# A transformer block on eight cores: who splits the weights, and where the relu is squared

## The chip, the cores and the metric

One Trainium2 chip, 8 cores, one program on all of them. The time is the device time of the slowest core in microseconds (us). Lower is better.

## What is computed

One block of a streaming encoder for 1024 tokens of 1024 channels in float32, with 16 meta tokens ahead of them:

```python
h = layer_norm(concat(meta_tokens, x))
p = h @ W_in                                   # 4864 columns: q f i g | q k v | gate_A gate_B
A = hgrn2(p)                                   # gated linear recurrence, chunks of 64
B = sliding_window_attention(p)                # grouped heads, sinks, window of 128
m = sigmoid(gate_A) * (A @ W_pa) + sigmoid(gate_B) * (B @ W_pb)
h = layer_norm(alpha * h + m @ W_o)
h = layer_norm(alpha * h + relu(h @ W_up)**2 @ W_down)      # W_up 1024 x 4096, W_down 4096 x 1024
return h[:, 16:]
```

## The kernel before

Each core computes 128 tokens of its own and, for the recurrence, the forget and input projections of all tokens before them. No core talks to another. So every core reads all weights.

**Weights.** They come in granules of 128 x 1024 float32 (512 KB), numbered 0 to 117 in the order in which TensorE first needs them. There are 12 slots. For full precision each operand of a product is cut in two: a rounded high part and the low part that is left. For a granule this takes a transfer (SyncE's queue, L382), a rounding copy on ScalarE (`w_hi`, L823, called by `w_high(upto)`), and a subtraction `w_lo = w_raw - w_hi`, written over `w_raw`: the split. VectorE does 88 splits (L1086, `w_low(upto)`), GpSimd the 30 whose numbers stand in `LO_POOL` (L1554, `split(upto)`). TensorE then runs three matmuls of 512 columns for each 128 rows of weights (high x high, low x high, high x low; `product`, L458), six for a granule. When a granule is done its slot is free for the one twelve places later.

**Order.** Each engine's queue is written out by hand, and the engines meet by semaphores only. `w_high(n)` and `w_low(n)` mean: all granules below n that are not yet done. TensorE waits for a granule with `lo_sem(g)`, which names VectorE's or GpSimd's semaphore.

**The stages.** First the projections of own tokens, then one tile after another of earlier tokens through the recurrence, with the attention between them (up to about 200 us). Then, with granule numbers:

- gates 2 and 3 (granules 30 to 37), of which `gate(n)` on VectorE (L1369) adds the bias and frees a PSUM bank for `pb{n}`, and ScalarE's `gate(n)` takes the sigmoid. `whole_state` (L1171, L1176) makes the recurrence's state; its first input comes from the transposes on L544 that follow gate 2, and TensorE reads the state inside gate 3 (`recurrence_outputs`).
- the attention projection `pb0`, `pb1` (38 to 41) and the recurrent projection `pa0`, `pa1` (42 to 45). `gated_attention` (L1403) and `merged` (L1422, L1424) form m in two halves, which TensorE transposes (L544) and `merged_low` (L1428) splits.
- the output projection `wo` (46 to 53), then `residual_stats` (L1449, L1444, L1459, L1462), GpSimd's reciprocal square root (L1559, L1560), the scaling in three pieces (L1466, L1469), the transposes (L766), and `h1_low` (L1475).
- the feed-forward (54 to 117) in eight blocks b of 512 hidden channels: `up{b}` on TensorE (4 granules), `relu` on ScalarE (L1043, PSUM to SBUF), `squared` on VectorE (L1502, max(x, 0) times the relu), TensorE's transposes (L544), `u_high` on ScalarE and `u_low` on VectorE (L1507), `down{b}` (4 granules). TensorE's order is up(b+2), transposes of b+1, down(b).
- the second norm and the output.

Of the kernel before, what the change touches and what calls it, by code (L numbers as in the profile page):

```python
# [132 lines left out]
GATES = BLOCKS.index(("w_in", 0, 2, C_GATE, HALF))  # L133
MIX, FFN = BLOCKS.index(("w_proj_b", 0, 2, 0, HALF)), BLOCKS.index(("w_up", 0, 2, 0, HALF))

LO_POOL = [g for g in range(NG) if (g >= GATES and g % 4 == 3) or (MIX <= g < FFN + 4 and g % 2) or g == 9]


def build(nc, x_own, x_ext, x_prior, ln_emb_g, ln_emb_b, weights, b_gate, lb_logits, a_norm_g, sink, ln1_g, ln1_b,
# [140 lines left out]
    def sem(name):  # L280
# [12 lines left out]
    act_whi, dve_wlo, pool_wlo = (sem(n) for n in ("act_w_hi", "dve_w_lo", "pool_w_lo"))  # L293
# [15 lines left out]
    act_pqT, act_prob, act_es, act_PT, act_obT, act_gate, act_o, act_oaT, act_mT, act_h1T, act_ur, act_uT = (  # L309
        sem(n) for n in ("act_pqT", "act_prob", "act_sinkexp", "act_probT", "act_obT", "act_gate", "act_o", "act_oaT",  # L310
                         "act_mT", "act_h1T", "act_relu", "act_uT"))
# [21 lines left out]
    def lo_sem(g):  # L333
        return (pool_wlo, LO_POOL.index(g) + 1) if g in LO_POOL else (dve_wlo, g + 1 - sum(m < g for m in LO_POOL))
# [121 lines left out]
    def _(pe):  # L456
# [321 lines left out]
        def up(b):  # L778
# [5 lines left out]
            if b >= 2:  # L784
                pe.wait_ge(dve_us, b - 1)
# [3 lines left out]
        def transpose_u(b):  # L789
            pe.wait_ge(dve_us, b + 1)  # L790
# [27 lines left out]
    def _(act):  # L818
# [245 lines left out]
    def _(dve):  # L1064
# [15 lines left out]
        def w_low(upto):  # L1080

            for g in range(given[0], min(upto, NG)):
                if g not in LO_POOL:
                    dve.wait_ge(*hi_sem(g))
                    s = slot_of(g)
                    V.tensor_tensor(w_lo[:, s, :], w_raw[:, s, :], w_hi[:, s, :].bitcast(F32), ALU.subtract  # L1086
                                    ).then_inc(dve_wlo, 1)
# [286 lines left out]
        for j in range(2, PRIOR):  # L1374
# [43 lines left out]
        w_low(48)  # L1418
# [19 lines left out]
        def residual_stats(n, out, quarters, before, first, second):  # L1438
# [241 lines left out]
```

## Time and profile before

| what | value |
|---|---|
| median of 3 runs | 364.65 us (362.54 to 364.82) |
| the profiled execution, its own time | 364.66 us |
| its span on core 2, the slowest | 362.9 us |
| TensorE busy | 329.3 us (91%) |
| VectorE busy | 288.0 us (79%) |
| ScalarE busy | 205.0 us (56%) |
| GpSimd busy | 111.4 us (31%) |
| weight transfers | 118 of 512 KB, 7.1 us from issue to landing |

Engines are PE (TensorE, its matmuls), PEld (its weight loads), DVE (VectorE), ACT (ScalarE), POOL (GpSimd) and SP (SyncE). A busy share is a mean over stages with different limits: the last stage with many matmuls has a busy TensorE throughout, the one before it doesn't.

### The profile page before, as it was taken

How to read it: one execution, taken by the hardware profiler on the slowest of the kernel's cores; microseconds unless marked ns; L12 is line 12 of the kernel's file. 1: busy time of each engine (PE TensorE's matmuls, PEld its weight loads, DVE VectorE, ACT ScalarE, POOL GpSimd, SP SyncE). 2: the span in 40 equal slices, each digit the busy share in tenths (PEclk: the TensorE clock that was granted, in tenths of full speed). 3: DMA queues.
4: the chain of work that ended last, by engine and by line, in shares of the span. 5: the costliest groups of instructions: out<-in, count | busy, mean ns of one | idle time of the engine just before them, and what ended most of it. 6: DMA issues, size and time to landing. Idle time of an engine off the chain costs nothing.

```text
span 362.9 us, 4390 instructions; the slowest of 8 cores (355.9 to 362.9 us)
## 1 busy us (share of the span) xinstructions
PE 329.3 (91%) x1649; PEld 266.8 (74%) x1649; DVE 288.0 (79%) x344; ACT 205.0 (56%) x271; POOL 111.4 (31%) x74
## 2 busy tenths in 40 slices
PE   4598999989979999999999996876999999999991
PEld 4376558767868787878888884655888888888881
DVE  1788879998981858787316868897798998999985
ACT  1555766658441477555517986530667569657540
POOL 1013007900010001030202569763142364446221
PEclk9698999999998999999889889889888889898898
DMA  7998640545426100035999989656399999999911
GB/s 188 336 341 262 197 100 3 202 133 158 117 62 178 56 0 3 0 117 140 261 338 307 303 269 305 210 184 176 117 293 322 335 337 325 336 332 320 364 47 58
DMA packets 22628, 73.75 MB, mean 203 GB/s; under 512 B 4048, under 2 KB 4432, under 8 KB 22480
## 3 DMA queue, kind: packets, MB, share of 16 engines
q1 hardware_dynamic: 22608, 73.48, 63.8%
q8 instruction: 13, 0.21, 0.2%
q14 instruction: 7, 0.06, 0.1%
HBM read 72.39 MB, written 1.05 MB: 202 GB/s over the span
## 4 chain that ended last, share of the span: by engine, by line
PE 59%; DVE 24%; issue 5%; DMA 4%; POOL 3%; ACT 2%; SPq 2%; POOLq 0%; DVEq 0%
PE ps L458 56%; DVE w_lo L1086 5%; DMA w_raw<-in_weights 4%; DVE stats L1092 2%; PE ps L544 2%; DVE hT_lo L1123 2%; DVE xb L1099 2%; DVE ma L1424 1%; SPq L382 1%; POOL rstd L1560 1%; DVE fl L1140 1%; PE ps L538 1%; DVE kk L1147 1%; DVE sg L1133 1%; POOL w_lo L1554 1%
## 5 line engine op out<-in xcount | busy, mean ns | idle before, releaser
L1086 DVE TENSOR_TENSOR w_lo<-w_raw,w_hi 128x1024 fp32r<-128x1024 f32 x88 | 139.7, 1626 | 9.2 <-ACT w_hi L823 8.8
L823 ACT ACTIVATE w_hi<-w_raw 128x1024 fp32r<-128x1024 f32 x118 | 116.8, 1054 | 22.6 <-DMA w_raw<-in_weights 22.3
L458 PE MATMUL ps<-w_hi,hT_hi 128*128 128x512 f32 (+2 forms) x280 | 115.8, 413 | 5.5 <-ACT vwin L823 1.9
L1554 POOL TENSOR_TENSOR w_lo<-w_raw,w_hi 128x1024 fp32r<-128x1024 f32 x30 | 83.6, 2796 | 104.4 <-ACT w_hi L823 104.4
L458 PE MATMUL ps<-w_lo,hT_hi 128*128 128x512 f32 (+2 forms) x280 | 112.9, 403 | 0.0
L458 PE MATMUL ps<-w_hi,hT_lo 128*128 128x512 f32 (+2 forms) x280 | 112.5, 402 | 0.0
L458 PEld LDWEIGHTS ps<-w_hi,hT_hi 128*128 128x128 f32 (+1 forms) x280 | 54.7, 195 | 21.5 <-issue 6.3
L458 PEld LDWEIGHTS ps<-w_hi,hT_lo 128*128 128x128 f32 (+1 forms) x280 | 54.7, 195 | 13.0 <-issue 0.3
L458 PEld LDWEIGHTS ps<-w_lo,hT_hi 128*128 128x128 f32 (+1 forms) x280 | 54.8, 196 | 11.4 <-issue 0.3
L1559 POOL TENSOR_SCALAR rstd<-mv 128x1 f32<-128x1 f32 x11 | 3.8, 347 | 103.4 <-DVE mv L1094 83.6
L458 PE MATMUL ps<-w_hi,uT_hi 128*128 128x512 f32 (+1 forms) x68 | 27.7, 407 | 0.0
L458 PE MATMUL ps<-w_hi,uT_lo 128*128 128x512 f32 (+1 forms) x68 | 27.0, 398 | 0.0
L458 PE MATMUL ps<-w_lo,uT_hi 128*128 128x512 f32 (+1 forms) x68 | 27.0, 397 | 0.0
L823 ACT ACTIVATE hT_hi<-ps 128x1024 fp32r<-128x1024 f32 (+2 forms) x13 | 10.7, 826 | 25.1 <-PE ps L766 16.9
L1133 DVE TENSOR_TENSOR sg<-sg,omlrow 128x512 f32<-128x512 f32 (+1 forms) x8 | 5.5, 685 | 17.7 <-ACT sg L853 17.7
L1043 ACT ACTIVATE ur<-ps 128x512 f32<-128x512 f32 x8 | 4.8, 598 | 23.8 <-PE ps L458 23.8
L853 ACT ACTIVATE sg<-ps 128x512 f32<-128x512 f32 (+1 forms) x8 | 4.8, 596 | 23.0 <-PE ps L458 22.9
L1099 DVE SCALAR_TENSOR_TENSOR xb<-xb,mv,lng 128x1024 f32<-128x1024 f32 x8 | 12.9, 1608 | 4.7 <-POOL rstd L1560 4.7
L458 PEld LDWEIGHTS ps<-w_hi,uT_lo 128*128 128x128 f32 x68 | 13.8, 202 | 2.6
L458 PEld LDWEIGHTS ps<-w_hi,uT_hi 128*128 128x128 f32 x68 | 13.8, 203 | 2.3
L458 PEld LDWEIGHTS ps<-w_lo,uT_hi 128*128 128x128 f32 x68 | 13.8, 203 | 2.3
L538 PE MATMUL ps<-ident,xb 128*128 128x128 f32 x72 | 10.7, 294 | 3.9 <-DVE xb L1195 3.3
(216 smaller groups left out, 413.5 us busy)
## 6 DMA issues: line engine op xcount, KB each, us to landing
w_raw<-in_weights SPq DMA_DIRECT2D x118, 512.0 KB, 7.1
xb<-in_x_prior SPq DMA_DIRECT2D x7, 512.0 KB, 6.5
gates<-in_b_gate SPq DMA_DIRECT2D x1, 1024.0 KB, 6.3
lng<-in_ln_g SPq DMA_DIRECT2D x2, 512.0 KB, 9.0
lnb<-in_ln_b SPq DMA_DIRECT2D x2, 512.0 KB, 9.9
xb<-in_x_own SPq DMA_DIRECT2D x2, 256.0 KB, 3.5
lng<-in_ln_emb_g SPq DMA_DIRECT2D x1, 512.0 KB, 8.2
lnb<-in_ln_emb_b SPq DMA_DIRECT2D x1, 512.0 KB, 9.0
```

Source lines behind the costliest of these rows:

```text
L458: return nc.tensor.matmul(o, lhsT, rhs, start=start, stop=stop, skip_group_check=True)
L538: last = nc.tensor.transpose(ps[:, 2 + k // 4, P * (k % 4):P * (k % 4 + 1)], xb[:, i % 3, P * k:P * (k + 1)], ident[:, :])
L544: last = nc.tensor.transpose(ps[0:rows, bank, P * h:P * (h + 1)], src(h), ident[:, :])
L823: return fn(dst, src, ACT.Copy)
L853: fn(sg[0:rows, :], ps[0:rows, U[name] % 2, :], ACT.Sigmoid).then_inc(act_unit, 1)
L1043: fn(ur[:, b % 2, :], ps[:, b % 2, :], ACT.Relu).then_inc(act_ur, 1)
L1086: V.tensor_tensor(w_lo[:, s, :], w_raw[:, s, :], w_hi[:, s, :].bitcast(F32), ALU.subtract).then_inc(dve_wlo, 1)
L1092: ins = V.bn_stats(stats[:, i % 2, half, :], halves[half])
L1099: link(V.scalar_tensor_tensor(tile, tile, mv[:, i % 2, 0:1], g, ALU.subtract, ALU.mult))
L1123: V.tensor_tensor(hT_lo[:, s, :, :].rearrange("p k n -> p (k n)"), ps[:, 2:4, :].rearrange("p b n -> p (b n)"), hT_hi[:, s, :, :].rearrang ...
L1133: link(V.tensor_tensor(sg[0:rows, :], sg[0:rows, :], omlrow[0:rows, :], ALU.mult))
L1554: G.tensor_tensor(w_lo[:, s, :], w_raw[:, s, :], w_hi[:, s, :].bitcast(F32), ALU.subtract).then_inc(pool_wlo, 1)
```

## The change

GpSimd splits no weights any more: `LO_POOL`, its semaphore and `split` are gone, and VectorE's `w_low` takes every granule. The squared relu is made on ScalarE, by a Relu from PSUM into `ur` and a Square from `ur` into `us`, both in SBUF; TensorE waits for ScalarE's semaphores there. VectorE's order is changed in three places: `whole_state` stands ahead of the splits below 38 and of gate 2, the fourth gate behind the splits below 44; the splits around the merges are placed anew; and granule 55 is split between the two halves of the first residual.

```diff
-LO_POOL = [g for g in range(NG) if (g >= GATES and g % 4 == 3) or (MIX <= g < FFN + 4 and g % 2) or g == 9]
...
     def lo_sem(g):
-        return (pool_wlo, LO_POOL.index(g) + 1) if g in LO_POOL else (dve_wlo, g + 1 - sum(m < g for m in LO_POOL))
+        return dve_wlo, g + 1
...
             if b >= 2:
-                pe.wait_ge(dve_us, b - 1)
+                pe.wait_ge(act_ur, b - 1)
...
         def transpose_u(b):
-            pe.wait_ge(dve_us, b + 1)
+            pe.wait_ge(act_us, b + 1)
...
-        def relu(b):
+        def squared_relu(b):
             unit_done(act, f"up{b}")
             if b >= 2:
-                act.wait_ge(dve_us, b - 1)
+                act.wait_ge(pe_uT, b - 1)
             fn(ur[:, b % 2, :], ps[:, b % 2, :], ACT.Relu).then_inc(act_ur, 1)
+            act.wait_ge(act_ur, b + 1)
+            fn(us[:, b % 2, :], ur[:, b % 2, :], ACT.Square).then_inc(act_us, 1)
...
+        w_low(36)
+        whole_state()
         w_low(38)
         gate(2)
-        whole_state()
-
-        w_low(42)
+
+        w_low(44)
         gate(3)
-        w_low(44)
...
         w_low(46)
         gated_attention(1)
-        w_low(48)
+        w_low(49)
...
         merged(0)
+        w_low(50)
         merged_low(0)
         merged(1)
-        w_low(53)
+        w_low(51)
         merged_low(1)
-        w_low(58)
+        w_low(55)
...
-        residual_stats(n1, res, 1, "wo10", "wo01", "wo11")
+        residual_stats(n1, res, 1, "wo10", "wo01", "wo11", lambda: w_low(56))
...
-        w_low(64)
-        squared(0)
         w_low(68)
-        squared(1)
         u_low(0)
         for b in range(2, NBLK):
             w_low(UNITS[U[f"up{b}"]][1][-1] + 5)
-            squared(b)
             u_low(b - 1)
...
-                if g in LO_POOL:
-                    pool.wait_ge(*hi_sem(g))
-                    G.tensor_tensor(w_lo[:, s, :], w_raw[:, s, :], w_hi[:, s, :].bitcast(F32), ALU.subtract
-                                    ).then_inc(pool_wlo, 1)
```

VectorE's queue from the splits ahead of gate 2 to the second gated attention (`gates` is a gate, `etot` and `S_100` the state, `mb` a gated attention), before:

```order
L1086 TENSOR_TENSOR w_lo<-w_raw,w_hi 128x1024 x5
L1369 TENSOR_TENSOR gates<-ps,gates 128x512
L1171 COPY etot<-ps 128x4
L1176 SCALAR_TENSOR_TENSOR S_100<-S_100,etot,ps 128x128 x4
L1086 TENSOR_TENSOR w_lo<-w_raw,w_hi 128x1024 x2
L1369 TENSOR_TENSOR gates<-ps,gates 128x512
L1086 TENSOR_TENSOR w_lo<-w_raw,w_hi 128x1024
L1409 SCALAR_TENSOR_TENSOR o_gated<-ps,orms,gg 128x128 x4
L1403 TENSOR_TENSOR mb<-ps,gates 128x512
L1414 TENSOR_TENSOR oaT_lo<-ps,oaT_hi 128x512
L1086 TENSOR_TENSOR w_lo<-w_raw,w_hi 128x1024
L1403 TENSOR_TENSOR mb<-ps,gates 128x512
```

The same place after the change:

```order
L1083 TENSOR_TENSOR w_lo<-w_raw,w_hi 128x1024 x4
L1168 COPY etot<-ps 128x4
L1173 SCALAR_TENSOR_TENSOR S_100<-S_100,etot,ps 128x128 x4
L1083 TENSOR_TENSOR w_lo<-w_raw,w_hi 128x1024 x2
L1366 TENSOR_TENSOR gates<-ps,gates 128x512
L1083 TENSOR_TENSOR w_lo<-w_raw,w_hi 128x1024 x6
L1366 TENSOR_TENSOR gates<-ps,gates 128x512
L1406 SCALAR_TENSOR_TENSOR o_gated<-ps,orms,gg 128x128 x4
L1400 TENSOR_TENSOR mb<-ps,gates 128x512
L1411 TENSOR_TENSOR oaT_lo<-ps,oaT_hi 128x512
L1083 TENSOR_TENSOR w_lo<-w_raw,w_hi 128x1024 x2
L1400 TENSOR_TENSOR mb<-ps,gates 128x512
```

The state has moved ahead of two splits and gate 2, and six splits (38 to 43) instead of two stand between the last two gates.

VectorE's queue from the first merge (`ma`) to the first residual (`res`), before:

```order
L1422 TENSOR_TENSOR ma<-ps,gates 128x512
L1424 TENSOR_TENSOR ma<-ma,mb 128x512
L1428 TENSOR_TENSOR mT_lo<-ps,mT_hi 128x512
L1422 TENSOR_TENSOR ma<-ps,gates 128x512
L1424 TENSOR_TENSOR ma<-ma,mb 128x512
L1086 TENSOR_TENSOR w_lo<-w_raw,w_hi 128x1024 x3
L1428 TENSOR_TENSOR mT_lo<-ps,mT_hi 128x512
L1086 TENSOR_TENSOR w_lo<-w_raw,w_hi 128x1024 x2
L1449 SCALAR_TENSOR_TENSOR res<-res,ps 128x512 x2
```

The same place after the change:

```order
L1083 TENSOR_TENSOR w_lo<-w_raw,w_hi 128x1024 x3
L1419 TENSOR_TENSOR ma<-ps,gates 128x512
L1421 TENSOR_TENSOR ma<-ma,mb 128x512
L1083 TENSOR_TENSOR w_lo<-w_raw,w_hi 128x1024
L1425 TENSOR_TENSOR mT_lo<-ps,mT_hi 128x512
L1419 TENSOR_TENSOR ma<-ps,gates 128x512
L1421 TENSOR_TENSOR ma<-ma,mb 128x512
L1083 TENSOR_TENSOR w_lo<-w_raw,w_hi 128x1024
L1425 TENSOR_TENSOR mT_lo<-ps,mT_hi 128x512
L1083 TENSOR_TENSOR w_lo<-w_raw,w_hi 128x1024 x4
L1448 SCALAR_TENSOR_TENSOR res<-res,ps 128x512
L1083 TENSOR_TENSOR w_lo<-w_raw,w_hi 128x1024
```

Three splits (46 to 48) stand ahead of the first merge instead of one, one instead of three ahead of the second low part, and five around the first residual half instead of two ahead of both.

VectorE's queue from the low parts of the normalised rows (`hT_lo`) to the first low part of the feed-forward (`uT_lo`), before:

```order
L1475 TENSOR_TENSOR hT_lo<-ps,hT_hi 128x256
L1475 TENSOR_TENSOR hT_lo<-ps,hT_hi 128x512
L1086 TENSOR_TENSOR w_lo<-w_raw,w_hi 128x1024 x4
L1502 SCALAR_TENSOR_TENSOR us<-ps,ur 128x512
L1086 TENSOR_TENSOR w_lo<-w_raw,w_hi 128x1024 x3
L1502 SCALAR_TENSOR_TENSOR us<-ps,ur 128x512
L1507 TENSOR_TENSOR uT_lo<-ps,uT_hi 128x512
```

The same place after the change:

```order
L1476 TENSOR_TENSOR hT_lo<-ps,hT_hi 128x256
L1476 TENSOR_TENSOR hT_lo<-ps,hT_hi 128x512
L1083 TENSOR_TENSOR w_lo<-w_raw,w_hi 128x1024 x12
L1501 TENSOR_TENSOR uT_lo<-ps,uT_hi 128x512
L1083 TENSOR_TENSOR w_lo<-w_raw,w_hi 128x1024 x2
```

The squares are gone from VectorE, and granules 56 to 67 are split in one go, 56 among them, which stood ahead of the norm before.

## Rows read from the trace of the kernel before

**Rows 1.** List of cores: span and mean granted TensorE clock.
```profile
core 2: 362.9 us, clock 0.914
...
core 5: 359.6 us, clock 0.944
...
die 1 (median of its cores): 357.7 us, clock 0.946
```

**Rows 2.** Stages of core 2: length, busy time of PE, PEld, DVE, ACT, POOL; PEclk, DMA.
```profile
215.00:262.00 47.00, 36.89 (x169) 29.48 (x168) 38.82 (x40) 21.76 (x27) 28.20 (x13) 0.89 0.66 212
262.00:350.00 88.00, 88.00 (x369) 73.16 (x368) 82.33 (x57) 60.45 (x70) 38.88 (x14) 0.87 0.93 310
```

**Rows 3.** Costliest groups: count, busy us, mean ns of one, idle before.
```profile
L1086 DVE TENSOR_TENSOR w_lo<-w_raw,w_hi 128x1024 fp32r<-128x1024 f32 x88 | 139.7, 1626 | 9.2 <-ACT w_hi L823 8.8
...
L1502 DVE SCALAR_TENSOR_TENSOR us<-ps,ur 128x512 f32<-128x512 f32 x8 | 5.4, 681 | 0.6 <-ACT ur L1043 0.6
...
L1043 ACT ACTIVATE ur<-ps 128x512 f32<-128x512 f32 x8 | 4.8, 598 | 23.8 <-PE ps L458 23.8
```

**Rows 4.** VectorE of core 2 in order of time: start us, us.
```profile
197.94 3.50 DVE L1086 TENSOR_TENSOR w_lo<-w_raw,w_hi 128x1024 fp32r<-128x1024 f32 x3
...
220.57 2.84 DVE L1086 TENSOR_TENSOR w_lo<-w_raw,w_hi 128x1024 fp32r<-128x1024 f32 x1
...
224.05 2.12 DVE L1424 TENSOR_TENSOR ma<-ma,mb 128x512 f32<-128x512 f32 x1
...
231.22 7.90 DVE L1086 TENSOR_TENSOR w_lo<-w_raw,w_hi 128x1024 fp32r<-128x1024 f32 x3
```

**Rows 5.** GpSimd of core 2 in order of time.
```profile
29.89 3.35 POOL L1554 TENSOR_TENSOR w_lo<-w_raw,w_hi 128x1024 fp32r<-128x1024 f32 x1 [3.07 <-ACT w_hi L823]
...
202.03 2.39 POOL L1554 TENSOR_TENSOR w_lo<-w_raw,w_hi 128x1024 fp32r<-128x1024 f32 x1 [4.64 <-ACT w_hi L823]
...
213.44 20.10 POOL L1554 TENSOR_TENSOR w_lo<-w_raw,w_hi 128x1024 fp32r<-128x1024 f32 x7
```

**Rows 6.** TensorE of core 2 in order of time.
```profile
204.42 0.70 PE L544 MATMUL ps<-ident,sg 128*128 128x128 f32 x4
...
212.32 0.43 PE L458 MATMUL ps<-w_hi,obT_hi 128*128 128x512 f32 x1
212.58 0.43 PE L458 MATMUL ps<-w_lo,obT_hi 128*128 128x512 f32 x1
...
215.41 0.40 PE L458 MATMUL ps<-w_hi,obT_hi 128*128 128x512 f32 x1
...
218.86 0.47 PE L458 MATMUL ps<-w_hi,oaT_hi 128*128 128x512 f32 x1
...
226.22 0.66 PE L544 MATMUL ps<-ident,ma 128*128 128x128 f32 x4 [3.02 <-DVE ma L1424]
...
230.24 0.63 PE L458 MATMUL ps<-w_lo,mT_hi 128*128 128x512 f32 x1
...
258.09 0.49 PE L458 MATMUL ps<-w_hi,hT_hi 128*128 128x512 f32 x1
```

**Rows 7.** The chain that ended last, core 2: start us, us, what.
```profile
248.21 0.27 DVE mv L1462
...
249.90 2.49 DVE res L1469
...
252.43 0.45 PE ps L766 x2
...
257.01 10.66 PE ps L458 x42
...
355.64 0.43 DVE y L1459
```

**Rows 8.** Core 6, the feed-forward stage, columns as in rows 2.
```profile
262.00:350.00 88.00, 84.31 (x380) 68.65 (x378) 85.77 (x64) 56.25 (x65) 36.22 (x13) 0.96 0.88 292
```

**Rows 9.** VectorE of core 6 in order of time.
```profile
283.35 11.33 DVE L1086 TENSOR_TENSOR w_lo<-w_raw,w_hi 128x1024 fp32r<-128x1024 f32 x6
```

More of the change, by code:

```diff
@@ L291, in build @@
         "h_saved", "h_in", "bgate_in", "normg_in", "vmb_in", "ln1_in", "ln2_in", "out_saved"))
-    act_whi, dve_wlo, pool_wlo = (sem(n) for n in ("act_w_hi", "dve_w_lo", "pool_w_lo"))
+    act_whi, dve_wlo = sem("act_w_hi"), sem("dve_w_lo")
     pe_unit, pe_quarter, pe_w, pe_hT, pe_D, pe_KV = (sem(n) for n in (
@@ L308, in build @@
                          "act_q_sig", "act_ln", "act_eD", "act_cross"))
-    act_pqT, act_prob, act_es, act_PT, act_obT, act_gate, act_o, act_oaT, act_mT, act_h1T, act_ur, act_uT = (
+    act_pqT, act_prob, act_es, act_PT, act_obT, act_gate, act_o, act_oaT, act_mT, act_h1T, act_ur, act_us, act_uT = (
         sem(n) for n in ("act_pqT", "act_prob", "act_sinkexp", "act_probT", "act_obT", "act_gate", "act_o", "act_oaT",
-                         "act_mT", "act_h1T", "act_relu", "act_uT"))
+                         "act_mT", "act_h1T", "act_relu", "act_us", "act_uT"))
     dve_seq, dve_h, dve_stats, dve_lo, dve_lbd, dve_of, dve_scan, dve_q, dve_X, dve_prod, dve_A, dve_rope = (
@@ L318, in build @@
                          "dve_obT"))
-    dve_gate, dve_oa, dve_oaT, dve_mb, dve_m, dve_mT, dve_h1, dve_h1T, dve_us, dve_uT, dve_out = (
+    dve_gate, dve_oa, dve_oaT, dve_mb, dve_m, dve_mT, dve_h1, dve_h1T, dve_uT, dve_out = (
         sem(n) for n in ("dve_gate", "dve_oa", "dve_oaT", "dve_mb", "dve_m", "dve_mT", "dve_h1", "dve_h1T",
-                         "dve_us", "dve_uT", "dve_out"))
+                         "dve_uT", "dve_out"))
     dve_wo = sem("dve_wo")
@@ L1049, in _ @@
         w_high(64)
-        relu(0)
+        squared_relu(0)
         w_high(68)
-        relu(1)
+        squared_relu(1)
         u_high(0)
@@ L1055, in _ @@
             w_high(UNITS[U[f"up{b}"]][1][-1] + 5)
-            relu(b)
+            squared_relu(b)
             u_high(b - 1)
@@ L1082, in w_low @@
             for g in range(given[0], min(upto, NG)):
[L1083 to L1087, printed above, removed]
+                dve.wait_ge(*hi_sem(g))
+                s = slot_of(g)
+                V.tensor_tensor(w_lo[:, s, :], w_raw[:, s, :], w_hi[:, s, :].bitcast(F32), ALU.subtract
+                                ).then_inc(dve_wlo, 1)
             given[0] = max(given[0], upto)
@@ L1432, in _, with residual_stats @@
         merged(0)
+        w_low(50)
         merged_low(0)
         merged(1)
-        w_low(53)
+        w_low(51)
         merged_low(1)
-        w_low(58)
-        def residual_stats(n, out, quarters, before, first, second):
+        w_low(55)
+        def residual_stats(n, out, quarters, before, first, second, between=lambda: None):
             quarter = HALF // 2
@@ L1449, in residual_stats @@
                 mark(V.scalar_tensor_tensor(out[:, hs], res[:, hs], ALPHA, ps[:, 2 + half, :], ALU.mult, ALU.add))
+                if half == 1:
+                    between()
             settle()
@@ L1540, in _ @@
         seq = [0]
-        given = [0]
         def link(ins):
@@ L1546, in link @@
             pool.wait_ge(pool_seq, seq[0])
-        def split(upto):
-            for g in range(given[0], min(upto, NG)):
-                s = slot_of(g)
-                if g in LO_POOL:
-                    pool.wait_ge(*hi_sem(g))
-                    G.tensor_tensor(w_lo[:, s, :], w_raw[:, s, :], w_hi[:, s, :].bitcast(F32), ALU.subtract
-                                    ).then_inc(pool_wlo, 1)
-            given[0] = max(given[0], upto)
         def inv_sqrt(dst, src, eps, scale=1.0):
@@ L1570, in _ @@
         inv_std(0)
-        split(6)
         inv_std(1)
-        split(12)
         inv_std(2)
@@ L1598, in _ @@
         inv_std(8)
-        split(40)
         pool.wait_ge(act_o, 1)
         inv_sqrt(orms[:, :], osum[:, :], RMS_EPS, 1.0 / P).then_inc(pool_orms, 1)
-        split(58)
         inv_std(PRIOR + 2)
-        split(NG)
         inv_std(PRIOR + 3)
```

8 lines of the change are left out of this document (removed).

## The prediction

> **What bounds the kernel now.** I read the list of cores first [rows 1]. Core 2 is the slowest at 362.9 us; the time of this execution, 364.66 us, is 1.76 us more. It equals the median of the runs shown (364.65), so the sum is made against it as it stands. The other die's median is 357.7 us, at a granted clock of 0.946.
>
> Then two stages of core 2 [rows 2]. From 262 to 350 us TensorE is busy for all 88.00 us at a granted clock of 0.87: there the matmuls and their clock set the time, and a faster VectorE gives nothing. From 215 to 262 us it is busy for 36.89 of 47 us, so 10.1 us are waiting, while VectorE (38.82 us) and GpSimd (28.20 us) are both at their busiest.
>
> Third, the costliest groups [rows 3]. A weight split takes VectorE 1.626 us on average. The order in time says why so long [rows 4]. At 197.94 three splits in a row take 3.50 us while GpSimd does nothing (it is idle for 4.64 us until 202.03 [rows 5]): one is about 1.22 us, each further one adds 1.14 us. The split at 220.57 takes 2.84 us, the three at 231.22 take 7.90 us, and an add of two SBUF tiles at 224.05 takes 2.12 us for the same 512 columns that cost 0.68 us in the product [rows 3]. The stretched ones lie beside GpSimd's seven splits in a row, 20.10 us from 213.44 on, or its next ones [rows 5]. So a GpSimd split takes its own 2.9 us and about 1.1 us of VectorE besides: 139.7 us less 88 x 1.22 is 32 us, over the 30 splits that GpSimd makes.
>
> **The change, part by part.** I follow core 2; times marked "now" are worked out from the rows, one operation after another.
>
> *All splits on VectorE.* Added: 30 x 1.22 = 36.6 us. Gone: the 32 us of stretching and the eight products, 5.4 us [rows 3]. VectorE's total hardly moves, so what counts is who waits for whom.
>
> *Start.* GpSimd ends granule 9 at 33.24 us [rows 5]. Now VectorE splits it behind a normalisation that no longer has a GpSimd split beside it, and ends at about 33.5: +0.2 us. The two granules behind it come earlier. Bounds: 0 and +1.2, one split. I take +0.2.
>
> *The third and fourth gate.* The state update moves ahead of two splits. It waits for the transposes at 204.42 [rows 6] and ends near 206.4, in time for its reader. But the last gate now stands behind six splits. Two splits and one gate end at 209.3, six splits at 1.14 us at 216.1, the gate at 216.7. TensorE wants it for the second attention projection at 215.41 [rows 6]: a new wait of 1.3 us. ScalarE's sigmoid of that gate waits with it, and behind that in ScalarE's queue stand two weight roundings and the rounding of the transposed output. So the first recurrent projection begins at 220.6 instead of 218.86 [rows 6]. Behind it on VectorE: two splits, a gated product, three splits, the merge, which ends at 228.2 now and at 226.17 before [rows 4]: +2.0 us so far. Bounds: 0, if TensorE comes to the gate later than this, and +2.8, if its clock brings it there sooner.
>
> *From the merge to the norm.* TensorE's transposes start at 228.2 instead of 226.22 [rows 6]. Before, three stretched splits (7.90 us [rows 4]) stand ahead of the second low part, on which TensorE waits. Now: split 49 until 229.3, low part 229.95, second merge 231.75, split 50 until 232.9, low part 236.2 (it waits for TensorE and ScalarE), splits 51 to 54 until 240.75, first residual 241.4, split 55 until 242.5, second residual 243.15. TensorE ends the output projection between 243 and 245. The statistics follow at VectorE's own pace, 2.65 us, so the mean is begun at 245.8; before, at 248.21 [rows 7]. The 2.0 us are paid back and 2.4 us are won.
>
> *The normalisation.* The first scaling, 256 columns, takes 2.49 us with a GpSimd split beside it [rows 7]. Half of the 512-column figures above would be 0.4 to 0.5 us: 2.0 us are won. The first transposes of the normalised rows start at 248.0 instead of 252.43 [rows 7]: 4.4 us in all.
>
> *What is late next.* Only splits up to 55 stand ahead of the norm; before, also 56. Granule 56 now waits behind the last low part, which ends at about 253.85, and is ready at 255.1, where TensorE would want it at 253.7. It started it at 258.09 [rows 6]: of the 4.4 us, 3.0 are left. From there VectorE makes a granule in 1.14 us and TensorE uses one in 6 x 10.66 / 42 = 1.52 us [rows 7], so the twelve splits that now stand in a row ahead of the first low part of the feed-forward end near 267.5, before the product that needs it.
>
> *Squared relu on ScalarE.* Added on ScalarE: a pass of 0.60 us and the wait on its own first pass, about 0.65 us in each of eight blocks; gone on VectorE: 0.68 us in each [rows 3]. The transposes that read the square come 24 matmuls later, so it hides; ScalarE has 60.45 us of work in 88 [rows 2] and goes to about 65. If a weight transfer comes late, this pass waits with the roundings in one queue; bounds are 0 and, with no cover at all, 0.65 us a block or 5.2 in all. The cover is the 24 matmuls, about 6 us, so I take 0.
>
> *Feed-forward.* TensorE never waited here, so the stage keeps its length and starts 3.0 us earlier; weight transfers are issued as slots come free and move with it. The tail is unchanged.
>
> Sum: +0.2 - 4.4 + 1.4 = -2.8 us, so 364.66 - 2.8 = 361.9 us. With the other cores, whose norms end 2 to 3 us before core 2's and gain 2 to 3 us by the same steps, core 2 stays the slowest or near it. The likeliest case's own range is 359.5 to 364: lower if the wait at the gate stays away (-2.0), higher if TensorE meets a further stretch at half clock, 1.2 GHz (matmuls of 0.63 us instead of 0.40 [rows 6]; seven of them, 1.5 us).
>
> **Rivals.** *A, the forecast:* 361.9 us.
>
> *B, the bound of the other die goes.* On core 6 VectorE bounds the feed-forward: six splits take 11.33 us [rows 9], VectorE is busy for 85.77 of 88 us, at a granted clock of 0.96 [rows 8]. Freed, a block needs 8 x 1.14 + 0.6 = 9.7 us of VectorE. If all cores had this clock, the slowest would be the one at 359.6 [rows 1], less about 2 at the start of the stage and, since transfers (share 0.88 [rows 8]) bound it next, about 3 in it: 354.6 + 1.76 = 356.4 us. Against it: core 2's die does not have that clock, and VectorE never held it there.
>
> *C, the clock takes the gain back.* The granted clock is 0.96 where VectorE makes TensorE wait and 0.87 where it never waits. From granule 56 on there are 62 x 6 = 372 matmuls and eight sets of transposes of 0.5 us. At the slower of the two usual paces, 0.26 us from start to start [rows 6], they last 372 x 0.263 + 4 = 102 us, against 97.5 before (258.09 to 355.64 [rows 6, 7]): +4.4, so 366.3 us. For it: all cores pause less. Against it: core 2 already runs this stage without a pause, at 0.87.
>
> By the Trainium skill ("TensorE: Matmul & The Clock Gate", "Seeing it yourself") a peak-current limit can hold a whole die at 13/16 of the clock, and an all-core kernel should be planned at 1.95 GHz; by that rule case C comes true. The trace agrees in part: the mean on the slower die is 0.87.
>
> *D, the gate decides, slower.* If TensorE, not VectorE, ends the output projection last, the 2.0 us of the gate stay, granule 56 adds 1.4, and only the scaling gives 2.0 back: with the start +1.6, and with one more half-clock stretch +3.1, so 367.8 us. It decides once TensorE loses over 2 us between 228 and 245. For it: the wait ahead of the merge (3.0 us [rows 6]) is as long as before, and a half-clock stretch follows it in the rows. Against it: the stretched splits that made TensorE wait are gone.
>
> **How the numbers follow.** A 0.63, B 0.16, C 0.14, D 0.07. The range 356.5 to 366.0 leaves out half of B and about half of C and D. About 1% is what a measurement of this kernel can tell from no change: below 361.0 or above 368.3. Faster: B and 0.24 from A's lower part, 0.40. Slower: 0.04 from the ends of C and D. Same: 0.56.
>
> **What would show it.** VectorE's 118 splits all near 1.2 us, 143 us in sum, and GpSimd busy for under 30 us; TensorE waiting about 1.3 us for a gate at the second attention projection and some 3 us for the merge, then for no split until granule 56, where 1 to 1.5 us; the first transposes after the norm about 4 us earlier. The forecast is wrong if splits stay above 1.5 us, if TensorE waits for splits or low parts inside the feed-forward, or if the slowest core's granted clock there is off 0.87 by more than 0.02.

## The result, and the profile after

| | before | after |
|---|---|---|
| median of 12 runs each, us | 364.12 (362.28 to 367.78) | 360.54 (358.53 to 361.50) |
| ratio to before, 95% interval | 1 | 0.9899 (0.9867 to 0.9932) |
| profiled execution, us (slowest core's span) | 364.66 (362.9, core 2) | 360.52 (358.5, core 0) |
| TensorE, VectorE, ScalarE, GpSimd busy, us | 329.3, 288.0, 205.0, 111.4 | 327.7, 273.1, 209.6, 31.5 |

The change takes 1.0% off, 3.6 us by the medians. The forecast was 361.9 us. In some executions a pair or a die of cores shows a clearly lower granted clock and the time is some per cent longer; such executions count in the medians of this text, and not in its ratios with an interval. The list of cores of the changed kernel answers to [rows 1]:

```profile
core 0: 358.5 us, clock 0.909
...
core 6: 355.9 us, clock 0.923
...
die 0 (median of its cores): 358.3 us, clock 0.916
die 1 (median of its cores): 354.7 us, clock 0.926
```

Both dies are some 3 us faster. Die 1 has less clock than before (0.926 for 0.946). The two stages of core 0, columns as in [rows 2]:

```profile
215.00:262.00 47.00, 41.77 (x185) 34.07 (x185) 37.74 (x51) 26.61 (x32) 1.15 (x2) 0.83 0.72 213
262.00:350.00 88.00, 88.00 (x378) 73.49 (x378) 69.89 (x68) 60.05 (x73) 0.00 (x0) 0.87 0.90 298
```

In the second stage TensorE is busy throughout at 0.87, as before, though VectorE has 12 us less to do there and GpSimd nothing. In the first stage it is busy for 41.77 of 47 us, not 36.89. The groups, answering to [rows 3]; the page's first, then two of ScalarE's list of groups:

```profile
L1083 DVE TENSOR_TENSOR w_lo<-w_raw,w_hi 128x1024 fp32r<-128x1024 f32 x118 | 137.9, 1224 | 6.0 <-ACT w_hi L819 5.9
```

```profile
L1041 ACT ACTIVATE us<-ur 128x512 f32<-128x512 f32 x8 | 5.1, 632 | 0.3
L1039 ACT ACTIVATE ur<-ps 128x512 f32<-128x512 f32 x8 | 4.8, 598 | 20.6 <-PE ps L454 20.6
```

VectorE is busy for 137.9 us with 118 splits of 1224 ns on average, and was for 139.7 us with 88 of 1626 ns. (Splits in a row overlap a little in the rows, so the busy time is less than count times mean.) VectorE of core 0 in order of time, start and duration in us, answering to [rows 4]:

```profile
206.32 6.89 DVE L1083 TENSOR_TENSOR w_lo<-w_raw,w_hi 128x1024 fp32r<-128x1024 f32 x6
213.13 0.68 DVE L1366 TENSOR_TENSOR gates<-ps,gates 128x512 f32<-128x512 f32 x1
214.40 1.13 DVE L1406 SCALAR_TENSOR_TENSOR o_gated<-ps,orms,gg 128x128 f32<-128x128 f32 x4 [0.58 <-POOL orms L1539]
...
225.80 0.69 DVE L1421 TENSOR_TENSOR ma<-ma,mb 128x512 f32<-128x512 f32 x1
...
245.65 0.88 DVE L1470 SCALAR_TENSOR_TENSOR res<-res,rstd,lnb 128x256 f32<-128x256 f32 x2 [0.51 <-POOL rstd L1539]
```

Six splits in a row take 6.89 us, or 1.14 us from one to the next. The add of the merge takes 0.69 us where [rows 4] have 2.12. The scaling is down to 0.88 us for two pieces.

TensorE of core 0, answering to [rows 6]:

```profile
201.57 0.60 PE L540 MATMUL ps<-ident,sg 128*128 128x128 f32 x4
...
213.87 0.68 PE L454 MATMUL ps<-w_hi,obT_hi 128*128 128x512 f32 x1 [2.17 <-DVE gates L1366]
214.35 0.63 PE L454 MATMUL ps<-w_lo,obT_hi 128*128 128x512 f32 x1
...
219.00 0.52 PE L454 MATMUL ps<-w_hi,oaT_hi 128*128 128x512 f32 x1
...
226.55 0.66 PE L540 MATMUL ps<-ident,ma 128*128 128x128 f32 x4 [2.56 <-DVE ma L1421]
...
246.19 0.88 PE L762 MATMUL ps<-ident,res 128*128 128x128 f32 x4 [1.04 <-DVE res L1470]
...
253.95 0.52 PE L454 MATMUL ps<-w_hi,hT_hi 128*128 128x512 f32 x1 [0.89 <-DVE w_lo L1083]
```

TensorE's waits on core 0 from 200 to 262 us (us in sum, times, longest) are all of them on VectorE:

```profile
PE ps L540 <- DVE ma L1421: 2.6, 1, 2.6
PE ps L454 <- DVE gates L1366: 2.2, 1, 2.2
PE ps L762 <- DVE res L1470: 1.0, 1, 1.0
PE ps L454 <- DVE w_lo L1083: 0.9, 1, 0.9
PE ps L454 <- DVE hT_lo L1476: 0.7, 1, 0.7
```

From 262 us on it waits for nothing on this core, and the chain that ended last goes through its matmuls up to this row, which answers to the last of [rows 7]:

```profile
350.75 0.43 DVE y L1460
```

**One core isn't the kernel.** The times above are core 0's, those ahead of the prediction core 2's, and each core comes to this region at a time of its own. I therefore measured stretches on all eight cores, from four landmarks of TensorE: the transposes that feed the state (`ident,sg`), those of the first merge (`ident,ma`), the first of the normalised rows (`ident,res`), and the first matmul of granule 56. Medians over the cores, us:

| kernel | state to merge | merge to norm | norm to granule 56 |
|---|---|---|---|
| before | 21.9 | 25.2 | 6.9 |
| after | 24.8 | 19.6 | 7.8 |

On average over the cores the landmark of the state lies at the same time, 202.15 us before and 202.12 after. From there to the norm the cores take 3.1 us less (47.56 to 44.45, means), from the norm to the end 0.3 us less (110.04 to 109.70). That is the change: 3.5 us, all but 0.4 of it between the state and the norm.

### The profile page after: what moved, and what is told of

Same layout as the page of the kernel before. It is cut to its first block, busy times and chain, and to the rows that moved or that the text cites. A ratio compares the mean times of both kernels' runs of the same rounds, so it can differ in the third digit from the quotient of the medians.

```text
span 358.5 us, 4384 instructions; the slowest of 8 cores (353.1 to 358.5 us)
## 1 busy us (share of the span) xinstructions
PE 327.7 (91%) x1649; PEld 265.5 (74%) x1649; DVE 273.1 (76%) x366; ACT 209.6 (58%) x279; POOL 31.5 (9%) x44
## 4 chain that ended last, share of the span: by engine, by line
PE 59%; DVE 24%; DMA 5%; ACT 4%; issue 3%; SPq 2%; POOL 1%; POOLq 0%; DVEq 0%; ACTq 0%
PE ps L454 55%; DVE w_lo L1083 8%; DMA w_raw<-in_weights 5%; PE ps L540 2%; ACT w_hi L819 2%; DVE xb L1096 1%; SPq L378 1%; DVE hT_lo L1120 1%; DVE stats L1089 1%; PE ps L534 1%; DVE log_lo L1150 1%; DVE X L1252 1%; DVE X L1251 1%; POOL rstd L1539 1%; DVE eD L1158 1%
## 5 line engine op out<-in xcount | busy, mean ns | idle before, releaser
L1083 DVE TENSOR_TENSOR w_lo<-w_raw,w_hi 128x1024 fp32r<-128x1024 f32 x118 | 137.9, 1224 | 6.0 <-ACT w_hi L819 5.9
L454 PEld LDWEIGHTS ps<-w_hi,hT_hi 128*128 128x128 f32 (+1 forms) x280 | 54.2, 194 | 21.9 <-issue 7.1
L454 PEld LDWEIGHTS ps<-w_lo,hT_hi 128*128 128x128 f32 (+1 forms) x280 | 53.9, 193 | 11.5 <-issue 0.3
L1538 POOL TENSOR_SCALAR rstd<-mv 128x1 f32<-128x1 f32 x11 | 4.7, 424 | 230.2 <-DVE mv L1463 136.4
L1501 DVE TENSOR_TENSOR uT_lo<-ps,uT_hi 128x512 fp32r<-128x512 f32 x8 | 5.5, 690 | 14.3 <-ACT uT_hi L819 14.3
L1096 DVE SCALAR_TENSOR_TENSOR xb<-xb,mv,lng 128x1024 f32<-128x1024 f32 x8 | 10.7, 1344 | 4.7 <-POOL rstd L1539 4.7
L1120 DVE TENSOR_TENSOR hT_lo<-ps,hT_hi 128x1024 fp32r<-128x1024 f32 x8 | 9.7, 1218 | 4.4 <-ACT hT_hi L819 4.3
```

The costliest lines, as they stand in the source:

```text
L454: return nc.tensor.matmul(o, lhsT, rhs, start=start, stop=stop, skip_group_check=True)
L1096: link(V.scalar_tensor_tensor(tile, tile, mv[:, i % 2, 0:1], g, ALU.subtract, ALU.mult))
L1120: V.tensor_tensor(hT_lo[:, s, :, :].rearrange("p k n -> p (k n)"), ps[:, 2:4, :].rearrange("p b n -> p (b n)"), hT_hi[:, s, :, :].rearrang ...
L1501: V.tensor_tensor(uT_lo[:, b % 2, :, :].rearrange("p k n -> p (k n)"), ps[:, 6 + b % 2, :], uT_hi[:, b % 2, :, :].rearrange("p k n -> p (k ...
L1538: link(G.tensor_scalar(dst, src, scale, eps, ALU.mult, ALU.add))
```

## The experiments

They ran on three chips, and on each the kernel before ran beside them: 367.86 us (366.71 to 369.52) on the first, 363.43 (359.97 to 383.90) on the second, 362.23 (361.15 to 364.09) on the third. So between chips only the ratios are compared.

| label | median us | ratio to before, 95% |
|---|---|---|
| first chip: pool_early_only | 363.78 | by the medians 0.989 |
| pool_ffn_only | 365.73 | 0.9931 (0.9907 to 0.9955) |
| squares_on_vector | 356.61 | 0.9676 (0.9647 to 0.9705) |
| fill_norm | 363.80 | 0.9875 (0.9825 to 0.9926) |
| second chip: changed_again | 358.96 | 0.9899 (0.9858 to 0.9940) |
| squares_on_vector_2 | 359.26 | 0.9898 (0.9863 to 0.9933) |
| gate_early | 356.65 | 0.9837 (0.9798 to 0.9876) |
| combined | 353.47 | 0.9751 (0.9708 to 0.9793) |
| third chip: idle_reads | 370.64 | 1.0229 (1.0185 to 1.0274) |
| idle_writes | 358.04 | 0.9874 (0.9832 to 0.9916) |
| merge_first | 355.90 | 0.9821 (0.9782 to 0.9859) |
| combined_2 | 352.54 | 0.9735 (0.9699 to 0.9770) |

### What a GpSimd split does to VectorE

Two runs put GpSimd back to work in the changed kernel, in blocks 0 to 5 of the feed-forward, on tiles that are dead by then. Nobody reads the result, no other engine waits for it, and the weights' slots are not touched. In one GpSimd reads SBUF, in the other it only writes.

```diff
         inv_std(PRIOR + 2)
+        for b in range(6):
+            pool.wait_ge(act_us, b + 1)
+            link(G.tensor_tensor(scratch[:, :, :], ma[:, :, :], mb[:, :, :], ALU.subtract))
+            link(G.tensor_tensor(scratch[:, :, :], ma[:, :, :], mb[:, :, :], ALU.subtract))
...
+            for _ in range(4):
+                link(G.memset(scratch[:, :, :], 0.0))
```

> The changed kernel, and GpSimd makes twelve subtractions of two dead SBUF tiles of 128x1024 into a third (two in each of the feed-forward's blocks 0 to 5), whose result nobody reads: as many reads as twelve weight splits, but none of the weights' slots and no semaphore that another engine waits for. Theory 'reading': GpSimd's own SBUF reads stretch VectorE's two-input operations, whatever they are for. The splits beside them then take 2.3 to 2.8 us instead of 1.22, VectorE's total rises by 10 to 16 us (273 to 284-290 us), and cores at full clock lose 1 to 4 us, cores at 0.81 nothing. Rival 'slots': what stretched VectorE before was the hand-over of slots between the two engines. Then all splits stay at 1.2 us, VectorE at 273 us, and the time is the changed kernel's.

> The changed kernel, and GpSimd fills a dead tile of 128x1024 with zeros 24 times (four in each of the feed-forward's blocks 0 to 5): GpSimd is busy about as long as in the run with reads, but reads nothing. Theory 'reading': no split is stretched, all at 1.2 us, VectorE's total at 273 us within 3, the time the changed kernel's within 1.5 us. Rival 'any GpSimd access': writes stretch too; splits beside a fill then take above 1.6 us and VectorE's total is above 280 us.

The groups of the run with reads, the slowest core:

```profile
L1084 DVE TENSOR_TENSOR w_lo<-w_raw,w_hi 128x1024 fp32r<-128x1024 f32 x118 | 162.0, 1424 | 7.5 <-ACT w_hi L820 7.3
...
L1582 POOL TENSOR_TENSOR scratch<-ma,mb 128x1024 f32<-128x1024 f32 x6 | 19.1, 3178 | 39.5 <-ACT us L1042 39.5
...
L1583 POOL TENSOR_TENSOR scratch<-ma,mb 128x1024 f32<-128x1024 f32 x6 | 19.6, 3259 | 0.5
```

And of the run with writes:

```profile
L1084 DVE TENSOR_TENSOR w_lo<-w_raw,w_hi 128x1024 fp32r<-128x1024 f32 x118 | 139.2, 1224 | 15.6 <-ACT w_hi L820 14.9
...
L1583 POOL MEMSET scratch<- 128x1024 f32 x24 | 23.0, 958 | 39.1 <-ACT us L1042 38.1
```

With reads the mean split goes from 1224 to 1424 ns. VectorE is busy for 296.3 us instead of 273.9 with writes, so each of GpSimd's twelve subtractions costs it 1.9 us (22.4 us over the run with writes, by twelve). With writes for 23 us no split is stretched: 1224 ns. So it is GpSimd's reading of SBUF that stretches VectorE, and neither the slots, nor the hand-over between two engines, nor GpSimd's being busy or writing. In order of time the two engines of the run with reads show one such meeting:

```profile
278.56 3.13 POOL L1582 TENSOR_TENSOR scratch<-ma,mb 128x1024 f32<-128x1024 f32 x1 [4.23 <-ACT us L1042]
281.76 3.26 POOL L1583 TENSOR_TENSOR scratch<-ma,mb 128x1024 f32<-128x1024 f32 x1
```

```profile
279.33 3.43 DVE L1084 TENSOR_TENSOR w_lo<-w_raw,w_hi 128x1024 fp32r<-128x1024 f32 x1
282.69 0.68 DVE L1502 TENSOR_TENSOR uT_lo<-ps,uT_hi 128x512 fp32r<-128x512 f32 x1
```

The split takes 3.43 us and ends 1.07 us after GpSimd's subtraction, which ended at 281.69: this fits a split that stood still and was then done at its own pace. The low part behind it reads one operand from PSUM, and takes its usual 0.68 us beside a running subtraction. The Trainium skill ("SBUF — State Buffer", "Who interferes with whom") says the same: VectorE and GpSimd share one pair of ports, whoever has it keeps it for the whole instruction, and a VectorE operation with two SBUF inputs takes it only against a GpSimd operation that reads SBUF.

The price was larger than expected: VectorE's total rose by 22 us where 10 to 16 were expected, and the time by 12.6 us over the run with writes, where 1 to 4 were. VectorE has 86.54 us of work in the 88 from 262 to 350 us on that core, and TensorE is at full clock, busy for 75.49 of them. That is case B's mechanism, made by hand:

```profile
262.00:350.00 88.00, 75.49 (x336) 59.01 (x335) 86.54 (x60) 58.26 (x71) 37.56 (x12) 1.00 0.94 291
```

### Which half of the moved splits

The kernel before, with GpSimd's list cut at granule 58. It keeps its 15 early splits in one run and its 15 late ones in the other.

```diff
+LO_POOL = [g for g in LO_POOL if g < 58]      # pool_early_only
...
+LO_POOL = [g for g in LO_POOL if g >= 58]     # pool_ffn_only
```

> The kernel before, with GpSimd's splits only below granule 58; the 15 splits of the feed-forward go to VectorE, nothing else moves. Theory (the gain is won between the gates and the norm, the feed-forward of the slowest core is bound by TensorE): within 1 us of before, 363 to 364.5 us, with all splits from 262 us on at 1.2 us. Rival (the gain is won by freeing VectorE in the feed-forward): at least 2.5 us faster than before, about 361 us.

> The kernel before, with GpSimd's splits only from granule 58 on; the 15 earlier ones go to VectorE in the order of before. Theory: 2 to 3.5 us faster than before, 360.5 to 362 us, as the whole change; the first transposes after the norm come 3 to 4 us earlier, and the other die's cores are still bound by VectorE in the feed-forward. Rival (the feed-forward pays): within 1 us of before.

With only the early splits gone the kernel was 2.1 us faster, within what was expected. The other expectation failed: with the late splits gone from GpSimd the time was not that of before, but some 4 us less, which is what the rival on record had said (at least 2.5 us). The rows show two reasons. The first is in VectorE's order, the scaling of the normalisation, first without and then with GpSimd's late splits:

```profile
246.16 0.88 DVE L1470 SCALAR_TENSOR_TENSOR res<-res,rstd,lnb 128x256 f32<-128x256 f32 x2 [0.51 <-POOL rstd L1561]
```

```profile
244.60 2.88 DVE L1470 SCALAR_TENSOR_TENSOR res<-res,rstd,lnb 128x256 f32<-128x256 f32 x2 [0.51 <-POOL rstd L1561]
```

The split beside the scaling is granule 59, one that I had counted to the feed-forward. So 2.0 of the norm's microseconds are a late split's. The second is in the list of cores:

```profile
core 0: 351.9 us, clock 0.964
...
core 2: 361.7 us, clock 0.919
...
core 7: 362.4 us, clock 0.909
```

On this chip every core was either near full clock or clearly below it, and each kind has a time of its own. Medians over the cores of all executions on the first chip, above and below a mean clock of 0.945:

| kernel | full clock, us (cores) | less, us (cores) |
|---|---|---|
| before | 357.9 (28) | 363.95 (108) |
| pool_ffn_only | 354.5 (14) | 361.9 (90) |
| pool_early_only | 351.3 (34) | 361.15 (14) |
| fill_norm | 349.45 (16) | 359.7 (32) |

At full clock, taking the late splits from GpSimd gives 6.6 us and the early ones 3.4: there VectorE set the pace of the feed-forward, as on core 6 of the kernel before [rows 8]. At the lower clock they give 2.8 and 2.1 us. The two gains don't add up in the changed kernel. On the same chip its version with the square on VectorE (below) ends at 351.3 us at full clock, where moving the late splits alone already is. What the early splits give seems to be taken back there by the changed order, whose two waits are tested below. The kernel's time is its slowest core's, so the smaller gain counts wherever one pair of cores has less clock.

### The place of the square

The changed kernel with the product `squared` back on VectorE, and the semaphores as before.

```diff
-            act.wait_ge(act_ur, b + 1)
-            fn(us[:, b % 2, :], ur[:, b % 2, :], ACT.Square).then_inc(act_us, 1)
...
+            V.scalar_tensor_tensor(us[:, b % 2, :], ps[:, b % 2, :], 0.0, ur[:, b % 2, :], ALU.max, ALU.mult
+                                   ).then_inc(dve_us, 1)
```

> The changed kernel with the squared relu back on VectorE (relu on ScalarE, product on VectorE), all else as changed. Theory (the place of the square is hidden either way): within 0.7 us of the changed kernel, 360 to 361.2 us. Rival (it pays, since VectorE's or ScalarE's queue delays the transposes): 1 us or more away, either side.

> The same kernel as in the run with squares on VectorE, beside the changed kernel. Theory (chance decided which cores kept their clock): the share of cores at 1.00 in the feed-forward is like the changed kernel's in this call, and cores of the same clock end within 1 us of its. Rival (the square on ScalarE costs clock): again over 80% of the cores at 1.00 and a median near 356.5 us, against 362 us or more for the changed kernel.

The first run gave 0.9676, which looked like a large gain from the old place. But 48 of its 56 cores were at full clock, those of the kernel before on the same chip mostly not. On the second chip nearly all cores of all kernels were, and it gave 0.9898 beside 0.9899 for the changed kernel (median core 354.6 and 354.8 us). On that chip, where both ran, the place of the square is worth nothing either way. Most of the 0.9676 was the clock's, but not all of it: at full clock the cores of this version end at 351.3 us on the first chip and at 354.6 on the second, those of the kernel before at 357.9 and 358.0. The weight transfers take 6.7 us from issue to landing in the profile of the first chip and 8.0 in that of the second, which would fit a kernel that waits for them once VectorE is free; no run here tests it.

### The changed kernel again

> The changed kernel itself, for its cores beside those of its variants on one chip. Theory (a core's span depends on its kernel and on whether its clock was 0.81 or 1.00 in the feed-forward): cores at 0.81 there end near 360.5 us, cores at 1.00 near 351.3, and the kernel's time is that of its slowest pair, 362 to 364 us. Rival (the place of the square changes how often the clock is cut): no fewer than two thirds of the cores run at 1.00 if the place does not matter, at most half if it does.

0.9899 once more, on a chip where nearly all cores had full clock. The same ratio comes from other terms there: at full clock part of it is the feed-forward's, by the table of the first chip; there is no profile of the kernel before on this one. The expectation that such cores end near 351.3 us failed: the median was 354.7.

### Granule 56 ahead of the norm's last low part

```diff
+        w_low(58)
```

> The changed kernel, with granules 56 and 57 split in VectorE's idle time ahead of the last low part of the normalised rows (it waits 2.65 us there). Theory: TensorE's wait of 0.9 us for granule 56 goes, 0.9 us faster than the changed kernel, about 359.6 us. Rival (the stage behind is bound by its transfers or its clock anyway): no faster than 0.3 us, 360.2 to 360.8 us.

Granules 56 and 57 are split while VectorE would wait for ScalarE's last `hT_hi`. TensorE's wait for 56 is gone, and the stretch from the norm to granule 56 falls from 7.8 to 6.5 us; before the change it was 6.9. What of it reaches the end can't be told here: 0.9875 and 0.9899 lie within each other's intervals.

### The fourth gate ahead of three splits

```diff
-        w_low(44)
+        w_low(41)
         gate(3)
+        w_low(42)
...
+        w_low(44)
```

> The changed kernel with the last gate behind three splits (38 to 40) instead of six, two more behind it and two behind the gated output. Theory: TensorE's wait of 2.2 us for that gate goes, and what follows up to the norm comes 1 to 1.5 us earlier, as VectorE has the same work ahead of the merge: cores of one clock end 1 to 1.5 us sooner than the changed kernel's. Rival (the merge's splits alone set that stretch): no sooner than 0.3 us.

One split (41) now stands right behind the gate and two (42 and 43) behind the gated output; the expectation counted one more. TensorE's waits from 200 to 245 us:

```profile
PE ps L540 <- DVE ma L1423: 3.1, 1, 3.1
PE ps L454 <- DVE oaT_lo L1413: 1.5, 1, 1.5
```

The wait for the gate is gone. A shorter one for the gated output's low part comes in, and the merge's stays. The stretch from the state to the merge falls from 24.7 to 22.1 us, and 2.3 us of that reach the end (358.96 to 356.65), where 1 to 1.5 were expected.

### The merge ahead of its splits

```diff
-        w_low(49)
         merged(0)
-        w_low(50)
+        w_low(48)
         merged_low(0)
+        w_low(49)
         merged(1)
```

> The changed kernel with one split less ahead of each merge: split 48 now follows the first merge's product instead of preceding it, 49 follows the first low part, 50 goes behind the second merge. Nothing of the gates, nothing ahead of the norm. Theory: TensorE's wait for the merge is 3.1 us because three splits (3.5 us) stand between the second gated attention and it; with 1 or 2 fewer the wait falls by 1.1 to 2.3 us, and of that 0.5 to 1.5 us reach the end (358.96 to 357.5-358.5 on the second chip's level; ratio to the kernel before 0.985 to 0.989). Rival: the splits that are put off come late for the output projection, TensorE waits for w_lo there instead, and nothing is gained.

```profile
PE ps L454 <- DVE gates L1366: 2.5, 1, 2.5
PE ps L454 <- issue: 0.9, 1, 0.9
```

The merge's 3.1 us are gone from the list of waits, and state to merge falls to 21.8 us with the gate as it was. It is 2.1 us faster than the run with idle writes on the same chip, whose ratio (0.9874) can't be told from the changed kernel's. That is more than was expected, and the expectation had mistold the edit: not one or two, but all three splits between the second gated attention and the merge go behind it, 3.5 us. From the merge to the norm every version of the changed kernel takes 19.6 us (median of its cores), so what the merge gains is kept up to the norm. It costs nothing there to do three splits more in this stretch, because they fill waits. In the changed kernel VectorE waits for 3.7 us between the merge and the norm on core 0, most of it ahead of the second low part:

```profile
234.02 0.69 DVE L1425 TENSOR_TENSOR mT_lo<-ps,mT_hi 128x512 fp32r<-128x512 f32 x1 [2.23 <-ACT mT_hi L819]
```

In `merge_first` VectorE waits there only for GpSimd's 0.5 us ahead of the scaling. ("issue" is a wait for nothing that the profile shows.)

### All three

> The changed kernel with the gate early, the first merge ahead of the splits 46 to 48, and granules 56 and 57 split in the idle time of the norm. Theory: 1 to 1.5 us from the gate, up to 1 us from the merge (VectorE's splits ahead of the residual stay), 0.9 us from granule 56: cores of one clock end 2 to 3.4 us sooner than the changed kernel's. Rival (VectorE's total work between the gates and the norm sets the norm whatever the order): only the 0.9 us.

> The kernel with all three edits (fourth gate behind three splits fewer, merge first, granule 56 split ahead of the norm) once more, on the chip of merge_first alone. Theory: the parts add up. It is 3 to 6 us faster than the changed kernel (ratio to the kernel before 0.972 to 0.980) and 2 to 4.5 us faster than merge_first alone. Rival: the 353.5 us of the run before were that chip's; the ratio to the kernel before is then above 0.983.

TensorE's waits from 200 to 262 us in the first of the two runs:

```profile
PE ps L762 <- DVE res L1471: 2.3, 1, 2.3
PE ps L454 <- DVE oaT_lo L1413: 1.5, 1, 1.5
PE ps L454 <- issue: 0.9, 1, 0.9
PE ps L454 <- ACT hT_hi L819: 0.5, 1, 0.5
```

| kernel | state to merge | merge to norm | norm to granule 56 |
|---|---|---|---|
| changed_again | 24.7 | 19.6 | 7.7 |
| fill_norm | 23.7 | 19.7 | 6.5 |
| gate_early | 22.1 | 19.6 | 8.0 |
| merge_first | 21.8 | 19.6 | 7.8 |
| combined_2 | 19.1 | 19.6 | 7.5 |

The first column's 5.6 us are the gate's 2.6 and the merge's 2.9 (fill_norm ran on another chip than the rest, so its 23.7 has its own clock). The time falls by 5.5 us on the second chip (358.96 to 353.47), where 2 to 3.4 were expected. The third edit shortens its own stretch only from 7.7 to 7.5 us: the wait is gone, but the matmuls there run at half clock instead. No run has the first two edits without the third, so the 1.1 us by which the 5.5 exceed the 2.3 of the gate and the 2.1 of the merge stay unassigned. At 0.9751 and 0.9735 of the kernel before, this version beats both kernels.

## Why the prediction was right, and where it was not

The time and the direction came out as forecast, and the mechanism, that VectorE's operations lose their stretching while its new order adds a wait at the gate, is what the rows show. Three sizes were off and in part made up for each other, which was luck. 360.54 us is also below the 361.0 that the prediction set as the bound of "faster": that outcome had 0.40, and "same" had 0.56.

**The stretching, and what follows from it.** Right: 1224 ns for a split (1.22 forecast), and its cause is shown by the two runs with idle work. GpSimd is busy for 31.5 us, not under 30: of its old 111.4 us the 83.6 of the splits are gone, but a small step of its own grew by 3.6 us (last section). VectorE's total fell by 14.9 us where mine hardly moved (−0.8). By the groups the splits fell by 1.8 us (139.7 to 137.9), the product by 5.4, and all other operations together by 7.7. Two things were mis-sized. I had priced the stretch of splits alone, and others stretched too. And I had taken 88 times the mean of a single split from a busy time in which splits in a row overlap: at the 1.17 us that a split adds now (137.9 by 118), the 88 had been stretched by some 37 us instead of 32, an estimate, or 1.2 us for each split of GpSimd. VectorE isn't the bound in the feed-forward of the slowest core, so it cost the sum nothing there.

**The start.** +0.2 us was forecast; the mean landmark of the state moved by 0.03. Between single cores of one execution it differs by some 5 us, and core 0's lay 2.9 us earlier than core 2's of before. So the −4.1 us between the two profiled executions are for the most part such a difference, and don't bear the sum out.

**The gate.** The mechanism was right, and the term was too small. The gate ended when forecast, 12.2 us after the state's transposes (12.3 worked out). But TensorE came to it 0.9 us sooner than the 10.99 us that I had copied from before, so it waited for 2.2 us, not 1.3. After the wait six matmuls ran at half clock (0.63 us each), and the first recurrent projection began 17.4 us after the landmark, not 16.2. Relative to the landmark the merge was 3.2 us later than on core 2 before, against +2.0 forecast and beyond its bound of +2.8; over all cores the mean is +2.5, within it. The half-clock stretch was named in the prediction, for the range, and not in the term.

**From the merge to the norm.** Right: 19.6 us, where the steps gave 248.0 − 228.2 = 19.8. In gate_early, merge_first and both runs with all three edits it is 19.6 too. The last step of it is VectorE's, as TensorE waits there for the scaled rows (1.0 us on core 0). But VectorE isn't alone in it: it waits for 2.2 us for ScalarE's `mT_hi`, as the prediction had allowed for. The scaling's 2.0 us are as forecast.

**Granule 56.** This step failed, by a misread row. [Rows 6] show a matmul at 258.09 which I took for granule 56's first. Each granule has six, and counted from the second transposes of the normalised rows it is granule 55's fourth. Granule 56 began three matmuls later:

```profile
258.66 0.40 PE L458 MATMUL ps<-w_hi,hT_lo 128*128 128x512 f32 x1
258.89 0.40 PE L458 MATMUL ps<-w_hi,hT_hi 128*128 128x512 f32 x1
```

So the wait should have come out as 0.6 us, not 1.4, and the sum as 361.1 instead of 361.9. It was 0.9. The 97.5 us of rival C start at the same wrong row; with the right one they are 96.8, and C would have come out 0.8 us slower.

**The feed-forward.** On cores with less than full clock it kept its length: 96.8 us from granule 56 to the last residual, on core 2 before (258.89 to 355.64) and on core 0 after (253.95 to 350.75). The granted clock was 0.87 in both, as forecast, TensorE waited for nothing, and the square hid. Cores 0 and 1, each against itself, took 0.6 us more.

**The sum.** With the true row it reads +0.2 at the start, +2.0 at the gate, −6.4 to the norm, +0.6 for granule 56: −3.6 us. Measured, as means over the cores, the same terms are 0.0, +2.5, −5.6 and +0.5, and −0.8 us from granule 56 to the end, for which 0 was forecast: −3.5 with unrounded terms. The −6.4 were worked out on core 2, where this stretch was 26.2 us; the mean over the cores was 25.4. The −0.8 comes from some cores only. Cores 2 and 3 run from granule 56 to the end in 102.0 and 101.9 us instead of 104.0 and 103.7, with a granted clock of 0.90 from 262 to 350 us where they had 0.87. Cores 6 and 7, which VectorE had held back before, gain some 1.5 us each. Cores 0 and 1 keep their 0.87 and gain nothing. Why the clock of one pair rose stays open. So the forecast time was near, but the gate, the norm and the feed-forward each missed by 0.5 to 0.8 us, and the misses of the first two were for the most part made up by the third. The misread row cost the forecast another 0.8 us.

**The rivals.** B, that the other die's bound goes, is real on cores with full clock (6.6 us for the late splits on the first chip) and did not decide, as most slow cores here had less. Of C a part was seen: die 1's clock fell from 0.946 to 0.926, and its gain to 3.0 us; the mechanism that I had for it, all matmuls at the slower pace, did not set in. The Trainium skill's limit of 13/16 ("TensorE: Matmul & The Clock Gate", "Seeing it yourself") does appear as a granted clock of 0.81, for a whole stage on the first chip of the experiments and for stretches here (core 0 after the change, 284 to 295 us); more on it below. D did not come true: VectorE ended the stage last. But two runs show that the waits at the gate and at the merge cost the changed kernel 2.3 and 2.1 us.

## What to carry to other kernels

Before work is given to GpSimd because it is idle, look at what VectorE does beside it: here a GpSimd subtraction of 128x1024 from SBUF took one to two microseconds from VectorE's operations with two SBUF inputs, and what stands on the critical path may be one of these. When an engine becomes faster, look at the order of its queue again: the changed kernel's own order had 5 us more in it. Twice three splits (3.4 us) were put behind a value that TensorE waits for, and each time 2.1 to 2.3 us reached the end. A stage length should be read on all cores and from a landmark inside the program, for the slowest core of two executions need not be the same or begin the stage at the same time.

## What the runs showed of the hardware

**On the chips of the experiments the clock goes by pairs of cores.** One window of the feed-forward on the first chip, 262 to 340 us, in the run `fill_norm` (columns as in [rows 2]), cores 0 and 2:

```profile
262.00:340.00 78.00, 78.00 (x312) 65.13 (x312) 57.05 (x53) 53.89 (x66) 0.00 (x0) 0.81 0.98 319
...
262.00:340.00 78.00, 76.18 (x357) 62.37 (x355) 63.18 (x59) 58.45 (x67) 0.00 (x0) 1.00 0.96 307
```

TensorE gets through 312 matmuls in the first and 357 in the second. Cores 0, 1, 4 and 5 had 0.81 throughout this window, cores 2, 3, 6 and 7 had 1.00, on both dies. In other runs it was other pairs, always 0 and 1, 2 and 3, 4 and 5, or 6 and 7 together: in no execution on the three chips was the mean clock of one core of a pair above 0.945 and that of the other below. The difference between the kinds is 10 us for that kernel, over twice what the change gives. On the second and third chip few cores were cut. The page named above lets the limit hold a whole die. That would fit the profile of the kernel before, where all four cores of die 0 had 0.87 from 262 to 350 us, but not the experiments; there the measurement decides, and it held pairs.

**VectorE can hold GpSimd up as well.** GpSimd's step ahead of the gated output, 128 x 4 elements, in the changed kernel:

```profile
209.49 3.78 POOL L1538 TENSOR_SCALAR orms<-osum 128x4 f32<-128x4 f32 x1 [55.00 <-ACT o_squares L1017]
213.35 1.02 POOL L1539 TENSOR_TENSOR orms<-orms,neghalf 128x4 f32<-128x4 f32 x1
```

In the kernel before it took 0.19 us (core 2):

```profile
212.18 0.19 POOL L1559 TENSOR_SCALAR orms<-osum 128x4 f32<-128x4 f32 x1 [3.29 <-ACT o_squares L1021]
```

Now it begins within six splits that stand in a row (206.32 to 213.21) and ends at 213.27, with the last of them; VectorE then waits for 0.58 us for its result. The same step took 3.76 to 3.78 us on cores 0 to 3 of `changed_again` and of `merge_first`. In `gate_early`, where three splits stand in a row, it takes 0.37 us.
